# The third query unit's parts in the arena, one down-projection split ahead of the gated product, and a pad 64 bytes shorter

### What is the reference?

```python
q = (h @ wq).reshape(Bsz, L, X_HEADS, X_HEAD_DIM)          # wq: 1024 x 1024
...
s = jnp.einsum('blhd,bmhd->bhlm', q, k).astype(jnp.float32) * (X_HEAD_DIM ** -0.5)
p = jax.nn.softmax(s, axis=-1).astype(h.dtype)
o = jnp.einsum('bhlm,bmhd->blhd', p, v).reshape(Bsz, L, D_MODEL)
return o @ wo                                               # _cross_attn
...
u = _causal_dwconv(h @ w_up, conv_w, conv_b)
a, b = jnp.split(u, 2, axis=-1)
return (jax.nn.gelu(a) * b) @ w_down                        # _conv_ffn
```

### What does the change do?

The third query unit (`u_wq[2]`) lies aside, at column 8192 of the arena, and is split right behind the last quarter of the normed input. With it out of the two alternating slots, the fourth query unit is split when unit 0 is done, in the place where the third stood, and the first unit of the way out when unit 1 is done; every later unit of the slots changes to the other slot. In the first feed-forward, the split of the last way down but two is moved ahead of the gated product of the tenth chunk. The pad in front of the arena has 56 columns of 4 bytes, not 72.

```diff
--- before.py
+++ after.py
@@ -1275,7 +1275,7 @@
         for i, pad in enumerate((40, 16)):
             self.sb(f"pad_g{i}", [P, pad])
             self.gTr.append(self.sb(f"g{i}T_parts", [P, 2, 2, SEQ], F32R))
-        self.sb("pad_arena", [P, 72])
+        self.sb("pad_arena", [P, 56])
         self.arena_cols = 26624 - 256
 
         self.over = {}
@@ -1404,7 +1404,7 @@
         assert sorted(turns) == list(range(len(lu)))
         self.turn = {u: i for i, u in enumerate(turns)}
 
-        self.aside, self.before = {}, {}
+        self.aside, self.before = {self.u_wq[2]: 8192}, {self.u_ffn[0]["a", 0]: self.u_wq[2]}
         for out, ff, then in ((self.u_wo, self.u_ffn[0], [self.u_ev[c] for c in self.ev_order[0:3]]),
                               (self.u_evo, self.u_ffn[1], self.u_od), (self.u_odo, self.u_ffn[2], [])):
             self.aside.update({out[WAY_OUT[2]]: 4096, ff["a", 0]: 8192, ff["b", 0]: 12288, ff["d", FI - 1]: 4096})
@@ -1425,7 +1425,8 @@
                     self.before[u] = last = kept[-2] if len(kept) >= 2 else None
                     kept.append(u)
 
-                self.frees.setdefault(last, []).append(u)
+                if u != self.u_wq[2]:
+                    self.frees.setdefault(last, []).append(u)
 
     def parts_of(self, u):
 
@@ -1815,12 +1816,16 @@
         self.act_conv("a", 0, cols)
         self.act_conv_b(0, cols)
         self.act_gate(0)
+        early = FI - 2 if self.ff_kind == 1 else None
         for i in range(1, FI):
-            self.act_freed(self.ff["a", i])
+            if i - 1 != early:
+                self.act_freed(self.ff["a", i])
             self.act_conv("a", i, cols)
             self.act_freed(self.ff["b", i])
             self.act_conv_b(i, cols)
             self.act_gelu(i)
+            if i == early:
+                self.act_freed(self.ff["a", i + 1])
             if i <= FI - 3:
                 self.act_freed(self.ff["d", i - 1])
             if i == FI - 1:
@@ -1871,11 +1876,15 @@
         self.dve_conv("a", 0, cols)
         self.dve_conv_b(0, cols)
         self.dve_gate(0)
+        early = FI - 2 if self.ff_kind == 1 else None
         for i in range(1, FI):
-            self.dve_freed(self.ff["a", i])
+            if i - 1 != early:
+                self.dve_freed(self.ff["a", i])
             self.dve_conv("a", i, cols)
             self.dve_freed(self.ff["b", i])
             self.dve_conv_b(i, cols)
+            if i == early:
+                self.dve_freed(self.ff["a", i + 1])
             if i <= FI - 3:
                 self.dve_freed(self.ff["d", i - 1])
             self.dve_gate(i)
@@ -2311,11 +2320,11 @@
         self.act_rms_tile(1, 256, [(3, out1[1, 3])], scr, sq, ss1)
         self.act_quarter(hf, 2)
         self.act_quarter(hf, 3)
+        self.act_split(self.u_wq[2])
         self.act_up_turn(q_fills[0], 0)
         self.act_freed(self.u_wq[0])
         self.act_up_turn(q_fills[1], 1)
-        for u in self.u_wq[1:3]:
-            self.act_freed(u)
+        self.act_freed(self.u_wq[1])
         self.act_exp(0)
 
         A.wait_ge(*self.unit_done(self.u_wq[3]))
@@ -2366,12 +2375,13 @@
         self.dve_rms_quarters(1, sq, ss1, W, xrow, self.s_xn)
         self.dve_quarter(hf, 2)
         self.dve_quarter(hf, 3)
+        self.dve_split(self.u_wq[2])
         self.dve_bias_rows()
         for c in range(4):
             if c == 3:
                 self.dve_max(0)
-            if c != 2:
-                self.dve_freed(self.u_wq[(0, 1, None, 2)[c]])
+            if c < 2:
+                self.dve_freed(self.u_wq[c])
             self.dve_evac(qf[c], qT[:, 2 * c:2 * c + 2, :])
         self.dve_max(1)
         self.dve_attention({2: [0], 3: [2], 4: [1, 3]}, also={0: lambda: self.dve_split(self.u_wo[WAY_OUT[1]])})
```

### Where does the old version spend its time?

How to read it: one execution, slowest core, us unless ns; L and a number is a source line. 1 busy time by engine, 2 the same in 40 slices (tenths; PEclk the granted TensorE clock), 3 DMA queues, 4 the chain that set the end, 5 groups by cost and what they waited for, 6 DMA issues and landing times. The chain is left out here.

```text
span 1254.3 us, 21189 instructions
## 1 busy us (share of the span) xinstructions
PE 1213.9 (97%) x8528; PEld 1111.3 (89%) x8528; DVE 900.1 (72%) x1266; ACT 609.4 (49%) x919; POOL 108.2 (9%) x148
## 2 busy tenths in 40 slices
PE   8999999999999999999998999999999999999997
PEld 5888888989999999899988999998986898999996
DVE  5876997665767888855678767767665689666677
ACT  2242213553656666634664555554423454655552
POOL 3893000003000000010000000000200000000000
PEclk9999999999999999999999999999999899999999
DMA  9544443625735676624335466677354205556560
GB/s 280 171 137 132 134 135 135 202 91 184 243 105 188 217 234 221 216 67 143 121 109 169 136 199 216 213 234 169 101 163 149 71 1 169 179 191 202 187 216 35
DMA packets 178735, 202.76 MB, mean 162 GB/s; under 512 B 21885, under 2 KB 163164, under 8 KB 178637
## 3 DMA queue, kind: packets, MB, share of 16 engines
q1 hardware_dynamic: 175083, 191.49, 48.2%
q0 software_dynamic: 3184, 9.77, 2.5%
q10 hardware_dynamic: 369, 0.13, 0.1%
HBM read 200.30 MB, written 1.08 MB: 161 GB/s over the span
## 5 line engine op out<-in xcount | busy, mean ns | idle before, releaser
L1483 DVE TENSOR_TENSOR w_parts<-raw,w_parts 128x1024 fp32r<-128x1024 f32 (+1 forms) x242 | 294.9, 1219 | 122.5 <-ACT w_parts L1472 117.2
L1766 PEld LDWEIGHTS ps<-hT_parts,w_parts 128*128 128x128 f32 x2880 | 332.1, 188 | 3.2 <-DVE w_parts L1483 1.0
L1766 PE MATMUL ps<-hT_parts,w_parts 128*128 128x256 f32 x2880 | 334.3, 277 | 0.4 <-DVE w_parts L1483 0.3
L1472 ACT CAST w_parts<-raw 128x1024 fp32r<-128x1024 f32 (+1 forms) x242 | 253.4, 1047 | 157.4 <-PE ps L1766 54.4
L478 PE MATMUL ps<-hT,ring 128*128 128x256 f32 x448 | 100.3, 385 | 1.2 <-DVE hT L321 1.2
L1536 PE MATMUL ps<-hT_parts,w_parts 128*128 128x256 f32 x816 | 98.6, 281 | 2.4 <-DVE w_parts L1483 1.5
L1536 PEld LDWEIGHTS ps<-hT_parts,w_parts 128*128 128x128 f32 x816 | 96.3, 189 | 3.1 <-DVE w_parts L1483 1.7
L478 PEld LDWEIGHTS ps<-hT,ring 128*128 128x128 f32 x448 | 85.6, 193 | 14.5 <-issue 1.6
L1890 DVE SCALAR_TENSOR_TENSOR arena_late<-ps,vecT,arena_late 128x255 f32<-128x255 f32 (+1 forms) x176 | 84.8, 482 | 10.9 <-ACT arena_late L1840 4.7
L1785 PE MATMUL ps<-w_parts,g0T_parts 128*128 128x512 f32 x360 | 87.3, 398 | 1.5 <-DVE w_parts L1483 1.5
L1785 PE MATMUL ps<-w_parts,g1T_parts 128*128 128x512 f32 x360 | 86.9, 395 | 0.0
(11 more groups left out here) (417 smaller groups left out, 1607.8 us busy)
## 6 DMA issues: line engine op xcount, KB each, us to landing
raw<-in_ffn_w_up SPq DMA_DIRECT2D x44, 1024.0 KB, 5.1
raw<-in_f_w_up SPq DMA_DIRECT2D x22, 1024.0 KB, 5.2
raw<-in_ffn_w_down SPq DMA_DIRECT2D x22, 1024.0 KB, 5.0
ring<-in_w_in SPq DMA_DIRECT2D x18, 1024.0 KB, 5.4
raw<-in_ev_w_in SPq DMA_DIRECT2D x15, 1024.0 KB, 5.4
raw<-in_f_w_down SPq DMA_DIRECT2D x11, 1024.0 KB, 4.9
ring<-in_x_wkv SPq DMA_DIRECT2D x8, 1024.0 KB, 5.4
ring<-in_w_out SPq DMA_DIRECT2D x4, 1024.0 KB, 6.6
```

The costliest lines, as they stand in the source:

```text
L1472: self.done(A, A.copy(high[:, c], self.raw[:, u % RAW, c]), self.s_hi)
L1483: self.done(V, V.tensor_tensor(low[:, c], self.raw[:, u % RAW, c], high[:, c].bitcast(F32), ALU.subtract), self.s_lo)
L1766: mm = T.matmul(self.ps[:, b, m * 256:m * 256 + 256], w[:, kk, m * P:(m + 1) * P], x[:, kk, :], start=kk == 0 and q == 0, stop=kk == KD - ...
```

### How fast was the old version?

| | |
|---|---|
| time, median of 3 runs | 1259.77 us (1254.82 to 1260.27) |
| the profiled execution: its time, its span | 1255.56 us, 1254.3 us |
| TensorE matmul busy | 1213.9 us, 97% |
| VectorE busy | 900.1 us, 72% |
| ScalarE busy | 609.4 us, 49% |
| DMA | 202.76 MB, mean 162 GB/s |
| mean granted TensorE clock | 0.988 of full speed |

### Faster or slower?

The edit cost 0.96% of the run time.

| | before | after |
|---|---|---|
| time, median of 5 runs | 1254.82 us (1253.50 to 1260.27) | 1268.19 us (1267.43 to 1272.36) |
| ratio to the kernel before, 95% interval | | 1.0096 [1.0075, 1.0117] |
| the profiled execution: its time, its span | 1255.56 us, 1254.3 us | 1268.29 us, 1267.0 us |
| TensorE matmul busy | 1213.9 us | 1216.9 us |
| mean granted TensorE clock | 0.988 | 0.984 |

The kernel is about 1% slower. The spans of the two profiled executions differ by 12.7 us.

The account below looks back on a forecast made before the run. TensorE, 97% busy, was taken to bound the kernel. Scores 11.3 us late, less about 1 us each for attention and feed-forward, plus perhaps 1 us of clock, gave about +10 us: 1270 us, range 1263 to 1276.

Parts of the forecast that it names:

- The 1.5 us wait for the third unit's split goes: Query stage: TensorE's 1.50 us wait for the split of the third query unit was to go.
- The load of the fourth query unit slips by 2.8 us, and TensorE stands in the middle of the third unit until about 305.8 us: Query stage: load issued at 297.8, not 294.97; TensorE, at its turn near 300.4, waits for ScalarE's copy until about 305.8.
- The scores wait for the way-out load and start 11.3 us late, at 316.1: Attention start: way-out load lands at 311.7, split 3.6 us, evacuation 0.7; scores start near 316.1 instead of 304.75.
- A lower clock after the stalls costs 1 us: After TensorE's stalls in the query stage: a lower clock may cost 1 us.
- The attention regains 1 us: Attention: its exponentials wait less, giving back about 1 us.
- The moved way down gives 1 us: End of the first feed-forward: of the moved way down's 1.46 us wait, about 1 us comes back.
- The sum, +10 us: Whole kernel: about 10 us slower, nothing later giving it back; slower by over 0.5% had chance 0.80.
- Not slower, if the way-out load lands near 304 us and the arena shortens operations: Alternative case: the stall shrinks to some 3 us and the shifted arena shortens operations by as much, about 1259 us.

### Why was the prediction right?

The main cause of the loss is that the change put two splits, each of which waits for a load, ahead of work on the same engine that TensorE needs at once. ScalarE split the fourth query unit before it made the copy of the second query unit that TensorE had to turn (transpose), and VectorE split the first way-out unit before it evacuated that query unit for the scores; a further split ahead of the bias rows' copies made both loads start later. The first attention scores started at 316.65 us instead of 304.75. With the three orders mended and all else as changed, the kernel took 1255.3 us, ratio 0.9976 [0.9958, 0.9993] to the kernel before (1257.70 us on the same chip), and the loss was gone.

Point by point:

- **The 1.5 us wait for the third unit's split goes.** Right: its product started with no wait. With the three orders mended this bought nothing that could be measured. In that kernel the second group of scores started 1.5 us sooner than before (310.75 against 312.24), the way out only 0.8 us sooner (327.15 against 327.94), and the end of the feed-forward 0.3 us (539.57 against 539.89).
- **The load of the fourth query unit slips by 2.8 us, and TensorE stands in the middle of the third unit until about 305.8 us.** Right: it was issued at 298.33 instead of 294.97, 3.4 us later, of which 0.5 us stood there before the stage, and the turn started at 306.42 after a wait of 5.77 us. This stall was hidden behind the next: with ScalarE's copy put ahead of that split alone, TensorE waited 12.71 us for the scores instead, and the ratio to the kernel before was 1.0079 [1.0053, 1.0105], not clearly below the 1.0096 of the change.
- **The scores wait for the way-out load and start 11.3 us late, at 316.1.** Right: 11.9 us late, of which 0.5 us stood there before the stage. With the way-out split alone moved behind the first row maxima, the kernel took 1262.99 us, ratio 1.0039. With the bias rows' copies alone put back ahead of the third unit's split, both loads came sooner and it took 1264.27 us, ratio 1.0054.
- **A lower clock after the stalls costs 1 us.** Too small. The first scores took 3.75 us instead of 1.89 and the fourth unit's product behind them 6.44 instead of 6.01: 2.3 us. The second half of the third unit was slow too (4.60 us instead of 2.98), but that lay hidden ahead of the wait for the scores.
- **The attention regains 1 us.** Wrong, it regained next to nothing. The lag behind the kernel before was 13.9 us at the second group of scores (312.24 to 326.15) and 13.8 us at the way out (327.94 to 341.73).
- **The moved way down gives 1 us.** Wrong: its wait of 1.46 us went, but the next way down then waited 0.71 us for its split and the last one 1.35 us, not 0.42, for the gated product. The waits of this place sum to 2.06 us, against 1.88 before. By the diff, ScalarE and VectorE had the same work left to do before the last product, in another order.
- **The sum, +10 us.** The direction and the chain of waits were right, the size a little small: the spans differ by 12.7 us and the medians by 13.4 us, and the interval of the ratio is 9 to 15 us. The terms of the prediction add up to 10.3 us (11.3 for the scores and 1 of clock, less two gains of 1). By the traces, 0.5 us that stood there before the stage, 0.1 more of the scores, 1.3 more of clock and the two gains that did not come bring them to 14.2, which is the lag at the end of the first feed-forward (539.89 to 554.11). The shorter pad then made up 1.3 us by 898 us, and the lag at the end was 12.7. That the measured 1268.19 lies so near to 1270 is in part luck: the 1270 stood on a time before of 1259.77 us, the median of three runs, and with two more it was 1254.82.
- **Not slower, if the way-out load lands near 304 us and the arena shortens operations.** It did not come so: the way-out load was split from 312.22 us, and even with the bias rows' copies put back ahead of the third unit's split only from 308.02.

That the pad made up the 1.3 us is shown by the run with the pad alone back at 72 columns: its lag was 12.00 us at the end of the first feed-forward and 12.04 us at the place where the changed kernel's had fallen from 14.22 to 12.89. The five other runs at 56 columns made up 0.8 to 1.6 us between the same two places. The products from the arena's parts took 68.7 us in it and 66.3 us with the shorter pad.

The undoing of the query part alone leaves the pad and the moved way down, and that kernel ran at a ratio of 0.9966 [0.9947, 0.9985]. So what is left is no part of the loss. The pad is the likelier source of that small gain, since the waits at the moved way down did not shrink in that run either (0.90 and 1.34 us), and between the same two places this kernel made up 1.2 us. That the pad accounts for all of it was not shown: put back alone to 72 columns in the changed kernel, it left the ratio at 1.0096.

### What carries over to other kernels?

When a buffer is moved so that one preparation can start sooner, follow what takes its old place in each engine's list: here the next two preparations slid forward, ahead of short evacuations, and each held them until a load had landed. Put work that TensorE needs now (evacuations, copies for a turn, rows that gate a queue of loads) ahead of any work that waits for a load. And when two stalls lie in series, take away the later one first: removing the earlier one alone moved the time by nothing that could be told from noise.

The Trainium skill says in "PSUM — Partial Sum Buffer", section "Engine vs sequencer instructions", that the queues of ScalarE and VectorE are strictly first in, first out. The trace agrees: ScalarE sat idle for 8.39 us ahead of a split that waited for its load, and its 0.58 us copy, which did not need that load, was made only behind the split.

### What did the runs show of the hardware?

A shift of the arena by 64 bytes changed the products whose moving operand lies in it. At a pad of 72 columns the 528 products of 128x256 took 287 ns in the mean before and 286 ns in the changed kernel, and the weight loads beside them 191 ns; at 56 columns they took 281 and 188 ns in the changed kernel, and 281 to 283 and 188 to 189 ns in the five other runs. A second group with its moving operand there, 132 products of 128x256, took 284 ns at 72 columns and 279 to 282 at 56. The products of 128x184 from the same parts did not move (275 ns in all eight traces), nor did the largest group of all, which lies elsewhere (277 ns before and after). Nothing in these runs says what in the address makes the difference.

The way-out load of 1 MB was issued at 295.41 us before and had landed only at 308.92, while the load just ahead of it was used 5.2 us after its issue. In that time the bias table's 21 loads of 128 KB ran beside it. Issued 2.93 us sooner, with the bias rows ahead of the split, the first way-out unit was in use 4.20 us sooner (308.02 against 312.22); why it gained more than it was brought forward was not tried.
